# Three mixers and an expert layer on eight cores: the order of the chunk products, the place of the block scores, which query tiles come first, and an order on VectorE

### Which function is being tuned?

```python
def gla_mixer(...):                 # mixer 1: 4 heads, chunks of 64 tokens
    def step(state, inp):           # lax.scan over the 4 chunks
        b = jnp.cumsum(g_, axis=2)
        o_inter = einsum('bhtk,bhkv->bhtv', q_ * exp(b), state)
        att = einsum('bhtk,bhsk,bhtsk->bhts', q_, k_, decay)
        o_intra = einsum('bhts,bhsv->bhtv', att, v_)
        new_state = state * exp(b_last) + einsum('bhsk,bhsv->bhkv', k_ * exp(b_last - b), v_)
        return new_state, o_inter + o_intra

def nsa_mixer(...):                 # mixer 2: 16 heads, three kinds of attention, summed with gates
    p_cmp = masked_softmax(einsum('bkgsd,bknd->bkgsn', q, k_cmp) * scale, ...)   # compressed blocks
    ...                             # selected blocks and window, over the same 256 tokens

def second_block(x, ...):           # mixer 3 and the experts
    y_m = _mlstm(...)               # 4 heads
    y_f = _forgetting_attention(...)  # 8 heads, normed queries and keys, forget gates
    h_res = h_res + concatenate([y_m, y_f], -1) @ w_out
    qh = _rmsnorm(h_res, norm_ffn) @ peer_query   # 8 heads x 256
    scores = einsum('thpc,hpnc->thpn', qh, sub_keys)
    ...                             # 16 best experts a head, rows of peer_u and peer_v gathered by their numbers
```

### Which lines change?

Four places are edited.

In mixer 1 the state products, the local products and the products with the state are each done in a run, with an even and an odd chunk in turn: states of chunks 0 and 1, local products of 0 and 1, states of 2, chunk 1 with its state, local products of 2 and 3, and chunks 2 and 3 with their states. VectorE's second state no longer waits for chunk 0's output.

In mixer 2 the turning of the shifts moves ahead of the last step of the values, and the 16 block scores are dealt, one after each of the first eight score products of rounds 0 and 1.

In the peer query, the 6 tiles held first are query tiles 0 to 5, then come the 3 of the ring and the other 7 held ones. The packing of the weights follows.

In mixer 3, ScalarE makes the high part of tile 12 ahead of the norms of the queries; VectorE does the reciprocal in two halves with the remainder of tile 11 between them (it stood behind the scaling that follows), and the remainder of tile 14 ahead of the forget scores (it stood behind them).

```diff
@@ -75,6 +75,7 @@
 AHEAD = AHEAD_FREE + AHEAD_PICKED + AHEAD_SPLIT
+AHEAD_HELD = AHEAD_FREE + AHEAD_PICKED - 1
@@ -859,27 +860,42 @@
-            for c in range(2):
-                for h in range(GH):
+            def chunk_local(c, h):
+                t, rows = c // 2, 64 * (c % 2)
+                return nc.tensor.matmul(chunk_out(c, h), attv[rows:rows + GC, h * TT + t, :], vv[rows:rows + GC, t, h * GDV:(h + 1) * GDV],
+                                        start=(h % 2 == 0), stop=(c == 0 and h % 2 == 1))
+            def chunk_state(c, h):
+                return nc.tensor.matmul(chunk_out(c, h), qbv[:, h, c * GC:(c + 1) * GC], stv[:, c % 2, h, :], start=False, stop=(h % 2 == 1))
+            for h in range(GH):
+                for c in range(2):
                     last = chunk_kv(c, h)
-                last.then_inc(kv_done, 1)
-            for c in range(NCH):
-                t, rows = c // 2, 64 * (c % 2)
-                if c == 2:
-                    pe.wait_ge(state_ok, 1)
-                    for h in range(GH):
-                        last = chunk_kv(c, h)
-                    last.then_inc(kv_done, 1)
-                if c:
-                    pe.wait_ge(state_ok, c)
-                for h in range(GH):
-                    last = nc.tensor.matmul(chunk_out(c, h), attv[rows:rows + GC, h * TT + t, :],
-                                            vv[rows:rows + GC, t, h * GDV:(h + 1) * GDV], start=True, stop=(c == 0))
-                    if c:
-                        last = nc.tensor.matmul(chunk_out(c, h), qbv[:, h, c * GC:(c + 1) * GC], stv[:, c % 2, h, :],
-                                                start=False, stop=True)
-                last.then_inc(go_done, 1)
+                    if h == GH - 1:
+                        last.then_inc(kv_done, 1)
+            for h in range(GH):
+                for c in range(2):
+                    last = chunk_local(c, h)
+                    if c == 0 and h == GH - 1:
+                        last.then_inc(go_done, 1)
+            pe.wait_ge(state_ok, 1)
+            for h in range(GH):
+                last = chunk_kv(2, h)
+            last.then_inc(kv_done, 1)
+            for h in range(GH):
+                last = chunk_state(1, h)
+            last.then_inc(go_done, 1)
+            for h in range(GH):
+                for c in range(2, 4):
+                    chunk_local(c, h)
+            pe.wait_ge(state_ok, 3)
+            for h in range(GH):
+                for c in range(2, 4):
+                    last = chunk_state(c, h)
+                    if h == GH - 1:
+                        last.then_inc(go_done, 1)
@@ -1012,7 +1028,6 @@
             keep_busy(6, 5)
-            nsa_values(3)
             shiftv = v3(negM, NHB)
@@ -1020,15 +1035,17 @@
             last.then_inc(mt_done, 1)
+            nsa_values(3)
             pe.wait_ge(cmp_dve, KCMP)
-            def block_scores(t):
-                for j in range(NP):
+            def block_score(t, j):
+                if t < TT:
                     last = nc.tensor.matmul(ps[:, 6 + t, 32 * j:32 * (j + 1)], rawv[:, 4 + j, t * P:(t + 1) * P], kcv[:, j // NG, :],
                                             start=True, stop=True)
-                last.then_inc(cs_done, 1)
+                    if j == NP - 1:
+                        last.then_inc(cs_done, 1)
@@ -1046,9 +1063,12 @@
                     nc.tensor.matmul(whole, bcast(pick_r[0:48, row:row + 1], P), shifts, start=True, stop=False)
+                    block_score(u, 4 * pr)
                     nc.tensor.matmul(whole[:, :, 0:P], causal[:, 0, :], bcast(mask, 2, P), start=False, stop=False)
+                    block_score(u, 4 * pr + 1)
                     for i, k_ in enumerate((k_hi2, k_lo2)):
                         nc.tensor.matmul(whole, k_[:, k, 0:P], q_two[:, pr, 2 * jp:2 * jp + 2, :], start=False, stop=(i == 1))
+                        block_score(u, 4 * pr + 2 + i)
                 for pr in range(2):
@@ -1085,10 +1105,8 @@
-            block_scores(0)
             pe.wait_ge(norm_dve, MTLO)
             scores(0)
-            block_scores(1)
             pe.wait_ge(norm_dve, VLO)
@@ -1355,15 +1373,19 @@
                     i = 2 * k + s // 2
+                    n = i - AHEAD_HELD
                     if s % 2 == 0:
-                        if i < in_ring:
-                            w_wait(pe, first + i)
-                        else:
+                        if 0 <= n < in_ring:
+                            w_wait(pe, first + n)
+                        elif n == in_ring:
                             pe.wait_ge(ahead_in, 16 * AHEAD)
-                    w = ring[:, (first + i) % RING, :] if i < in_ring else ahead[1 + i - in_ring]
+                    if i < AHEAD_HELD:
+                        w = ahead[1 + i]
+                    else:
+                        w = ring[:, (first + n) % RING, :] if n < in_ring else ahead[1 + i - in_ring]
                     last = nc.tensor.matmul(strip(0, s, 512), xpv[:, k, :], w[:, (s % 2) * 512:(s % 2 + 1) * 512],
                                             start=(k == 0), stop=(k == KC - 1), tile_position=(0, s * OWN))
-                    if s % 2 and i < in_ring:
+                    if s % 2 and 0 <= n < in_ring:
                         last.then_inc(tile_done, 1)
@@ -1664,14 +1686,14 @@
             nc.scalar.activation(og, og, ACT.Sigmoid).then_inc(og_ok, 1)
-            behind_hi(act, "mix_in", (8,))
+            behind_hi(act, "mix_in", (8, 9))
             act.wait_ge(fvar_ok, 3)
             nc.scalar.activation(wts, gm, ACT.Exp, bias=col(NEGM)).then_inc(mexp_ok, 1)
-            behind_hi(act, "mix_in", (9, 10, 11))
+            behind_hi(act, "mix_in", (10, 11))
             flogv = v3(flog, L2)
@@ -1911,8 +1933,8 @@
                 dve.wait_ge(kv_done, c + 1)
-                if c:
-                    dve.wait_ge(go_done, c)
+                if c == 2:
+                    dve.wait_ge(go_done, 2)
                 for h in range(GH):
@@ -2217,9 +2239,10 @@
             dve.wait_ge(fsd_ok, 1)
-            dlink(dve, nc.vector.reciprocal(fsall[:, 0:4 * L2], fsall[:, 0:4 * L2]))
+            nc.vector.reciprocal(fsall[:, 0:2 * L2], fsall[:, 0:2 * L2])
+            split_lo(dve, "mix_in", 11)
+            dlink(dve, nc.vector.reciprocal(fsall[:, 2 * L2:4 * L2], fsall[:, 2 * L2:4 * L2]))
             nc.vector.scalar_tensor_tensor(fall[:, 0:4 * L2], fall[:, 0:4 * L2], par("g_fk"), fsall[:, 0:4 * L2], ALU.mult, ALU.mult).then_inc(fn_ok, 1)
-            split_lo(dve, "mix_in", 11)
             dve.wait_ge(gm_done, 1)
@@ -2238,6 +2261,7 @@
             split_lo(dve, "mix_in", 13)
+            split_lo(dve, "mix_in", 14)
             dve.wait_ge(cols_ok, 2)
@@ -2247,7 +2271,6 @@
             last.then_inc(own_ok, 1)
-            split_lo(dve, "mix_in", 14)
             dve.wait_ge(sw_ok, 1)
@@ -2445,9 +2468,9 @@
     query = a["peer_query_2"][0].reshape(KC, P, 2, D).transpose(0, 2, 1, 3).reshape(2 * KC, P, D)
-    out[first:first + in_ring] = query[0:in_ring]
+    out[first:first + in_ring] = query[AHEAD_HELD:AHEAD_HELD + in_ring]
     out[total] = w_out[7]
-    out[total + 1:] = query[in_ring:]
+    out[total + 1:] = np.concatenate([query[:AHEAD_HELD], query[AHEAD_HELD + in_ring:]])
     base = plan["mix_k"][0]
```

### Where does the old version spend its time?

One profiled execution on the slowest core, in us unless ns is written; L12 is line 12 of the kernel. 1 busy time (PEld: TensorE's weight loads), 2 busy tenths in 40 slices (PEclk: granted clock), 3 DMA queues, 4 the chain that ended last, 5 costly groups with the idle time before them and its releaser, 6 DMA issues.

```text
span 1009.4 us, 14211 instructions; the slowest of 8 cores (996.9 to 1009.4 us)
## 1 busy us (share of the span) xinstructions
PE 844.0 (84%) x5610; PEld 703.0 (70%) x5610; DVE 690.4 (68%) x1198; ACT 463.5 (46%) x816; POOL 122.5 (12%) x123
## 2 busy tenths in 40 slices
PE   6999999999999989889999999999998988810000
PEld 5877578999999889657667899999987856300000
DVE  4585457777777888755335677777778485297778
ACT  5464345555555556775554555555555444010000
POOL 0000000000000027300000000000001001058781
PEclk9999999999999999999799999999999999755555
DMA  9455034666656636262004655555555754559995
GB/s 284 142 172 182 1 119 130 183 184 186 187 187 187 186 91 180 85 208 64 1 1 148 198 183 183 186 186 187 187 166 191 252 184 137 182 168 331 319 333 184
DMA packets 48194, 173.22 MB, mean 172 GB/s; under 512 B 5520, under 2 KB 6672, under 8 KB 47744
## 3 DMA queue, kind: packets, MB, share of 16 engines
q1 hardware_dynamic: 36096, 128.28, 40.2%
q0 software_dynamic: 11232, 40.90, 12.2%
q10 hardware_dynamic: 800, 3.14, 1.0%
HBM read 171.12 MB, written 0.13 MB: 170 GB/s over the span
## 4 chain that ended last, share of the span: by engine, by line
PE 63%; DVE 13%; POOL 8%; ACT 7%; DMA 4%; issue 3%; POOLq 0%; SPq 0%; ACTq 0%; DVEq 0%
PE ps L622 11%; PE ps L609 11%; PE ps L610 10%; PE ps L611 10%; POOL arena L1779 8%; PE ps L648 7%; DVE ring_lo L589 3%; DMA ring<-stream 3%; DMA arena<-peer_v,ids 1%; PE ps L1077 1%; ACT ps L1512 1%; PE ps L1051 1%; ACT early_hi L582 1%; PE ps L877 1%; PE ps L1364 1%
## 5 line engine op out<-in xcount | busy, mean ns | idle before, releaser
L609 PE MATMUL ps<-ffn_x_hi,ffn_hi 128*128 128x256 f32 x704 | 198.4, 282 | 2.2 <-DVE ffn_x_lo L477 2.2
L610 PE MATMUL ps<-ffn_x_lo,ffn_hi 128*128 128x256 f32 x704 | 198.5, 282 | 0.0
L611 PE MATMUL ps<-ffn_x_hi,ring_lo 128*128 128x256 f32 x704 | 198.3, 282 | 0.0
L589 DVE TENSOR_TENSOR ring_lo<-ring,ffn_hi 128x1024 fp32r<-128x1024 f32 x132 | 157.5, 1221 | 0.0
L582 ACT ACTIVATE ffn_hi<-ring 128x1024 fp32r<-128x1024 f32 x132 | 138.6, 1053 | 38.8 <-PE ps L622 38.8
L609 PEld LDWEIGHTS ps<-ffn_x_hi,ffn_hi 128*128 128x128 f32 x704 | 133.2, 189 | 4.7 <-issue 3.0
L610 PEld LDWEIGHTS ps<-ffn_x_lo,ffn_hi 128*128 128x128 f32 x704 | 132.7, 188 | 1.8
L611 PEld LDWEIGHTS ps<-ffn_x_hi,ring_lo 128*128 128x128 f32 x704 | 133.1, 189 | 0.0
L1419 ACT ACTIVATE arena<-ps,prm 128x256 f32<-128x256 f32 x88 | 49.7, 565 | 137.0 <-PE ps L611 136.8
L1393 PE MATMUL ps<-x,cst 128*32 128x256 f32 x16 | 1.9, 634 | 117.1 <-DVE x L2390 117.1
L589 DVE TENSOR_TENSOR ring_lo<-ring,early_hi 128x1024 fp32r<-128x1024 f32 x53 | 69.1, 1310 | 42.8 <-ACT early_hi L582 42.6
(11 more groups left out here) (556 smaller groups left out, 1886.9 us busy)
## 6 DMA issues: line engine op xcount, KB each, us to landing
ring<-stream SPq DMA_DIRECT2D x238, 512.0 KB, 4.4
arena<-stream POOLq DMA_DIRECT2D x9, 512.0 KB, 7.2
prm<-params SPq DMA_DIRECT2D x1, 1124.0 KB, 12.7
cst<-consts SPq DMA_DIRECT2D x1, 1033.0 KB, 16.3
x<-x_in ACTq DMA_DIRECT2D x2, 512.0 KB, 5.2
arena<-keys ACTq DMA_DIRECT2D x1, 1024.0 KB, 8.6
x<-stream POOLq DMA_DIRECT2D x2, 512.0 KB, 5.7
early<-stream POOLq DMA_DIRECT2D x2, 512.0 KB, 15.1
```

The lines of the kernel that those rows point to most:

```text
L589: nc.vector.tensor_tensor(ring_lo[:, n % RING, :], ring[:, n % RING, :], W_HI[name][tile % HI].bitcast(F32), ALU.subtract).then_inc(lo_ok, 1)
L609: nc.tensor.matmul(ps[:, bank, 0:width], w_hi[:, c, :], x_hi[:, c, :], start=(c == 0), stop=False)
L610: nc.tensor.matmul(ps[:, bank, 0:width], w_hi[:, c, :], x_lo[:, c, :], start=False, stop=False)
L611: last = nc.tensor.matmul(ps[:, bank, 0:width], w_lo[:, c, :], x_hi[:, c, :], start=False, stop=(c == KC - 1))
```

### What were the times without the change?

| | |
|---|---|
| median of 3 runs | 1014.73 us (1014.20 to 1014.81) |
| the profiled execution's own time | 1011.24 us |
| its span, slowest core | 1009.4 us (996.9 to 1009.4 over the cores) |
| TensorE busy | 844.0 us (84%) |
| VectorE, ScalarE busy | 690.4 us (68%), 463.5 us (46%) |
| HBM read | 171.12 MB, 170 GB/s over the span |

### Did it help?

New time over old: 0.9846, so faster.

The changed kernel takes **998.29 us** (median of 4 runs, 997.91 to 998.6) against 1014.77 before (median of 4 on the same chip): a ratio of 0.9846, interval 0.983 to 0.9862. The forecast was 997.4. On a second chip the same pair gave 998.88 against 1011.14, a ratio of 0.9884, interval 0.9856 to 0.9912. The two profiled executions differ by 1011.24 - 998.58 = 12.7. Executions in which one die ran some per cent longer at a lower clock are left out of every median and mean here. So the total was met, but the runs leave the gain open between 12.3 (1011.14 - 998.88) and 16.5 (1014.77 - 998.29), and that matters for the question which terms made it up.

A forecast was written before the change was run, and what follows sets the result against it. The slowest of eight cores sets the time, its chain mostly TensorE or what TensorE waits for. Gains of 13.5 per core plus 3.8 for the slowest make 17.3: 993.9 by the profiled execution, 997.4 us as median; range 991 to 1005.

The forecast's parts named there:

- Mixer 1: Chunk products: alternating chunks and runs of one form save TensorE 8.4, of which 6.7 us remains behind VectorE's remainders.
- The second rival: Mixer 1: even and odd local products wait for each other at their common bank; gain 4.5, total 999.6; chance 0.17.
- Mixer 2, block scores: Score rounds: dealing block scores behind wide products, less new idle time before the shifts' transposes, gains 0.7 us.
- I take half: Mixer 2: dealt block scores still cost 1.7 of their 3.42 us, as loads partly hide behind the wide products.
- idle 1.0: Mixer 2: transposes ahead of the last value product wait for VectorE's shifts, 0.9 us, 1.0 with the fillers' end.
- The clock: Mixer 2: without a stretch of narrow products the clock fall stays out, worth 3.8 us on the slowest core.
- The first rival: Mixer 2: the clock still falls on the slowest core, giving 1001.2 us; chance 0.2.
- Mixer 3: Tiles 11, 12 and 14: TensorE's waits of 0.84, 0.32 and 1.44 for late remainders go, gaining 2.6 us.
- Peer query: Held tiles first leave four row groups instead of seven behind the last ring tile, gaining 3.5 us.
- the lower bound's 0.58 a group: Peer query: a row group costs 0.58 us at the 2.4 GHz level, so three save at least 1.7.
- the 13.5: Gain forecast on each core: 6.7 mixer 1, 0.7 block scores, 2.6 mixer 3, 3.5 peer query.
- the 3.8 for the clock in mixer 2: Gain added for the slowest core only: its distance, 1009.4 - 1005.6, to the next core whose clock never fell.

The follow-up runs named there:

- the two further edits: The changed kernel plus VectorE's three remainders ahead of mixer 1's state updates and four more held tiles ahead of the peer query's ring tiles: 993.75 us, ratio 0.9802.

### Why the prediction came out

**Mixer 1: right, 6.7 forecast, 7.0 in the trace, 7.7 on the mean.** The pace, the end of the products (118.84 - 107.39 = 11.4 after the first, 115.7 - 104.2 = 11.5 forecast) and the next link, VectorE's remainders, all came as told. The second rival is out: local products of an even and an odd chunk write different partitions of one bank and run at 0.117 each, while one stream alone runs at 0.24. The page "TensorEngine Tiling (Array Packing)" of the Trainium skill, section Restrictions and Gotchas, says that different row tiles cannot access one PSUM bank at the same time; the trace does not agree for these two tiles (1.87 for sixteen instructions, where one after the other would take 16 x 0.24 = 3.8), and the measurement decides.

**Mixer 2, block scores: wrong.** "I take half" of the 3.42 was the step that failed. Dealing hides 0.2 of it (two rounds at 1.62 instead of two batches at 1.71): the narrow products stand in the chain in either place. With the idle 1.0, which came as told (0.99), a core whose clock holds loses about 0.8 instead of winning 0.7.

**The clock: the mechanism half right, the size not.** The forecast read three falls behind a batch as caused by the batch ("so I expect the fall to stay out"). It stayed out in the first profile, on all eight cores, and that made the step look right. The repeats show that it comes on some cores and not on others with either order: 25 of 56 with batches, 5 of 40 dealt with the value product last. That order makes the fall rarer and dearer; dealt with the value product first it is no rarer, 10 of 16. Its worth at the slowest core was 0 by itself on the old kernel (interval -3.4 to +1.9), 0 in the changed one (998.21 with it undone, 998.88 with it), and 6.1 to 7.5 with the two further edits. So 3.8 was no constant to be added. The first rival (the clock still falls on the slowest core) happened in some executions, not in all.

**Mixer 3: right, 2.6 forecast, 2.7 on the mean.** The three waits are gone. On core 0 of the profile only 2.05 of it arrives: from 785.36 to 858.12 before, from 774.84 to 845.55 after. One ring transfer ahead of these tiles took 8.89 where it took 8.13 (chain, after and then before):

```profile
795.35 8.89 DMA ring<-stream
```
```profile
805.86 8.13 DMA ring<-stream
```

**Peer query: right, 3.5 forecast, 3.1 on the mean.** On core 0 of the profile it was 4.4, because the four groups left ran at full clock (3.69, so 0.92 a group) and the seven before had not (1.16 a group). So the lower bound's 0.58 a group was too low, and the forecast took the low clock out of three groups only, where the change mostly took it out of the whole query (low on 26 of 32 cores with the ring tiles first, on 12 of 80 with the held ones). This effect on the clock the forecast did not name.

**The sum.** By the mean the four parts give 13.0 of the 13.5 that were forecast for each core, with block scores and clock together at nothing. What the total had on top of that on the first chip, 16.5 - 13.0, is not shown to be the clock: there the median of before stood 3.5 above its own profiled execution, the terms were read from that execution, and the forecast was set against the median. On the second chip the change brings 12.3. So the number was met to 1 us partly by luck: the 13.5 on each core stands, though one of its parts had the wrong sign, and the 3.8 for the clock in mixer 2 does not stand as told.

What stays open: what decides which core falls in mixer 2. All cores run the same instructions, and the score rounds of one execution start within 7 us of each other, on those that fall and those that do not.

### What carries over to other kernels?

Where an event comes on some cores and not on others, one profile is a sample of eight: an absence in one profile shows nothing until it is repeated, and the mean span over all cores and executions tells parts apart that the slowest core hides. Alternating the halves of the array and running one form of product at a time took TensorE's small products from 19.9 to 11.4 here; what bounds the stage next is found by following the other engines' program order from there. Narrow products dealt between wide ones were not hidden by them (1.62 of 1.71 remained): count them at full price, and count a changed order for what it does to the clock only after several profiles. And let an engine begin with what it already holds: the query that started at its input mostly kept its clock.

### What did the runs show of the hardware?

Two tiles on different row halves of the array wrote different partitions of one PSUM bank side by side (0.117 an instruction, sixteen in 1.87, against 0.24 for one tile alone). In mixer 2 the clock fell to its lower level on 40 of 112 cores, 1 to 11 us behind the first score product, and stayed there for 10 to 27 us while TensorE was busy throughout. Where it fell went with the order of the products: dealt with the value product last, all five falls came 5.1 to 5.2 behind the first score product and lasted 20.5; with batches, 24 of 25 came 5.6 to 7.5 behind it and lasted 14 to 17; dealt with the value product first, eight of ten came at 1.0 to 2.6 and lasted 24 to 27. Moving one dense product of 3 us away from the front of the rounds took the count from 5 of 40 to 10 of 16. In the peer query the clock was low on 26 of 32 cores when TensorE began with tiles that it had to wait for, and on 12 of 80 when it began with tiles that it held. And the tail behind the peer query, which the change leaves alone, differed from core to core by 8 us in the profile after (124 to 132), as much as the largest part of the change brought.
